# Other buffers for the dilated units' probabilities, GpSimd zeroing a value tile, and a new order around x's additions

## What was changed

The dilated probabilities used three pieces of 768 columns side by side in one area, and each overlapped the two dense buffers of 1,024 columns. Now the first of the three lies in `x_n2`, the other two at the starts of the two dense buffers, and their waits and zeroed ends follow. The zeros in rows 64 to 127 of the last value tile are written by GpSimd, after the row tiles are squared and its w_in slices are split; VectorE wrote them before. `LATE` is 28 where it was 30 (PAIRS is 21), the two additions of x stand ahead of VectorE's slices 27 and 28 where they stood ahead of 28 and 29, and the low halves of the new x ahead of slice 28 where they stood ahead of 30. TensorE transposes both halves of the new x before the second embedding product.

```diff
--- before.py
+++ after.py
@@ -131,7 +131,7 @@
 
 
 
-LATE = 30
+LATE = PAIRS + 7
 
 
 def in_pair(n):
@@ -271,11 +271,11 @@
             rope_tmp = alloc(st, "rope_tmp", [P, 2, 512])
             relb_r = alloc(st, "relb_split", [P, P], F32R)
         with ExitStack() as st:
-            probs = alloc(st, "probs", [P, max(2 * SEQ, 3 * PAD_A)])
+            probs = alloc(st, "probs", [P, 2 * SEQ])
         with ExitStack() as st:
             alloc(st, "probs_0", [P, SEQ])
             va_end = alloc(st, "VA_last", [HD, 512])
-        alloc(ctx, "place5", [P, max(2 * SEQ, 3 * PAD_A)])
+        alloc(ctx, "place5", [P, 2 * SEQ + P])
 
         with ExitStack() as st:
             tab_k = alloc(st, "tab_k", [P, 4, MT, HD // 2])
@@ -515,19 +515,22 @@
         def tiles_of(u):
             return TILES_A if u >= NB else MT
 
+        def dilated_probs(j):
+
+            return (x_n2, probs[:, 0:SEQ], probs[:, SEQ:2 * SEQ])[j][:, 0:PAD_A]
+
         def padded_of(u):
 
             if u < NB:
                 return probs[:, u % 2 * SEQ:u % 2 * SEQ + SEQ]
-            at = (u - NB) % 3 * PAD_A
-            return probs[:, at:at + PAD_A]
+            return dilated_probs((u - NB) % 3)
 
         def probs_of(u):
             return padded_of(u)[:, 0:keys_of(u)]
 
         def probs_before(u):
 
-            return u - 2 if u < NB + 2 else u - 3
+            return u - 2 if u < NB else u - 3
 
         def s_banks(u):
             b = 6 if u % 2 == 0 else 0
@@ -662,9 +665,11 @@
 
             def zero_pad(j):
 
-                if j < 2:
-                    gp.wait_ge(t_ready, 2 * (NB - 2 + j) + 2)
-                gp.memset(probs[:, j * PAD_A + KEYS_A:(j + 1) * PAD_A], 0.0).then_inc(pad_zero, 1)
+                if j:
+                    gp.wait_ge(t_ready, 2 * (NB - 3 + j) + 2)
+                else:
+                    gp.wait_ge(vb_lo, MT)
+                gp.memset(dilated_probs(j)[:, KEYS_A:PAD_A], 0.0).then_inc(pad_zero, 1)
 
             def split_slice(s):
                 slice_in(gp, s)
@@ -708,22 +713,26 @@
                 if by_pool(s):
                     split_slice(s)
 
+            gp.wait_ge(xn_sq, MT)
+            gp.wait_ge(w_lo_pool, KT)
+            gp.memset(VAT[HD:, LAST_M].bitcast(F32), 0.0).then_inc(va_zero, 1)
+            gp.wait_ge(va_zero, 1)
             gp.wait_ge(vb_lo, MT)
             for s in range(S_OUT, S_OUT + EARLY):
                 split_slice(s)
             for u in range(UNITS):
                 if u == NB - 1:
-                    zero_pad(0)
+                    zero_pad(1)
                 if u >= 2:
                     ot_add(u - 2)
                 if u % 4 == 3 and u >= 7:
                     gate_heads(u // 4 - 1)
                 if u == NB - 1:
-                    zero_pad(1)
+                    zero_pad(2)
                 if u % 4 == 3 and u < UNITS - 1:
                     divide_gate(u // 4)
                 if u == 0:
-                    zero_pad(2)
+                    zero_pad(0)
                 if u == 8:
                     split_p()
                 if u in SPLIT_AT:
@@ -1157,10 +1166,6 @@
                     tables()
                 if item_at(step) is not None and step != KT - 1:
                     item_low(item_at(step))
-                if step == KT + 5:
-
-                    dv.wait_ge(item_t, N_ITEMS)
-                    dv.memset(VAT[HD:, LAST_M].bitcast(F32), 0.0).then_inc(va_zero, 1)
                 if step in STATS and step:
                     row_stats(*STATS[step])
                 if step == KT:
@@ -1188,7 +1193,8 @@
                     dv.tensor_reduce(negmax[:, u:u + 1], s_banks(u), AX.X, ALU.min).then_inc(max_done, 1)
                     return
                 dv.wait_ge(u_in[h % BIASES], 16 * len(STRIP_RUNS) * (h // BIASES + 1))
-                dv.wait_ge(t_ready, 2 * probs_before(u) + 2)
+                if u > NB:
+                    dv.wait_ge(t_ready, 2 * probs_before(u) + 2)
                 row = U[:, h % BIASES, :]
                 bias = bass.AP(row.tensor, row.offset + KEYS_A - 1, [row.ap[0], [-1, KEYS_A]])
                 dv.tensor_tensor_reduce(out=probs_of(u), in0=s_banks(u)[:, 0:KEYS_A], in1=bias,
@@ -1260,11 +1266,10 @@
             for q in range(PAIRS, NS - S_OUT):
                 if q == PAIRS + 3:
                     yt_low(2)
-                if q == LATE - 2:
+                if q == LATE - 1:
                     add_x(0)
-                if q == LATE - 1:
+                if q == LATE:
                     add_x(1)
-                if q == LATE:
                     xn_low()
                 lo_slice(S_OUT + q)
             for i, (c, c0, c1, _) in enumerate(PARTS):
@@ -1428,7 +1433,7 @@
             def transpose_probs(u):
                 pe.wait_ge(exp_done, u + 1)
                 if u >= NB:
-                    pe.wait_ge(pad_zero, min(u - NB + 2, 3))
+                    pe.wait_ge(pad_zero, min(u - NB + 1, 3))
                 for b in range(2):
                     if u >= 1:
                         pe.wait_ge(pt_lo, 2 * (u - 1) + b + 1)
@@ -1556,9 +1561,10 @@
             pe.wait_ge(p_split, 1)
             pe.wait_ge(ot_out, UNITS)
             pe.wait_ge(y_read, UNITS // 4)
+            embed(0)
             for c in range(2):
-                embed(c)
                 transpose_xnew(c)
+            embed(1)
             for n, (c, c0, c1, _) in enumerate(PARTS):
                 for k in range(KT):
                     s = S_GATE + KT * c + k
```

## What the kernel has to compute

```
h = rms_norm(x, ln_g);  proj = h @ w_in
qa, ka, va, ga, qb, kb, vb, gb = split(proj)          # 8 dilated heads (a), 8 dense heads (b), 64 wide
qa, ka = rms_norm(qa) * scale, rms_norm(ka)
ya = mixture_of_dilations(qa, ka, va, rel_bias)       # three dilated bands, with a relative bias
qb, kb = rope(rms_norm(qb)) * scale, rope(rms_norm(kb))
yb = softmax(qb @ kb.T) @ vb                          # 2 key/value heads, 4 query heads each
y = concat([ya * silu(ga), yb * silu(gb)])
x = x + y @ w_out
x = x + (p @ w_ple) * sigmoid(x @ w_pgate)
```

## Baseline

| | |
|---|---|
| Times of three runs | 196.89, 197.29, 213.71 us (median 197.29) |
| The profiled execution: its own time | 196.93 us |
| The profiled execution: its span | 195.1 us, the slowest of 8 cores (194.0 to 195.1) |
| TensorE (PE) busy | 188.5 us (97%) |
| VectorE (DVE) busy | 151.7 us (78%) |
| ScalarE (ACT) busy | 132.8 us (68%) |
| GpSimd (POOL) busy | 69.1 us (35%) |
| Idle of TensorE put down to a wait | 1.5, 0.6, 0.6 and 0.2 us |

### Its profile

The page is one execution under the profiler, slowest core; times in us unless marked ns, Lnnn a source line. Parts: engine busy times, 40 slices in busy tenths (PEclk is TensorE's granted clock), DMA queues, the critical chain, the costliest instruction groups (busy, mean ns, idle before and its releaser), DMA issues.

```text
span 195.1 us, 3136 instructions; the slowest of 8 cores (194.0 to 195.1 us)
## 1 busy us (share of the span) xinstructions
PE 188.5 (97%) x1067; PEld 160.6 (82%) x1067; DVE 151.7 (78%) x272; ACT 132.8 (68%) x251; POOL 69.1 (35%) x97
## 2 busy tenths in 40 slices
PE   7999999999999999999999989999999999999992
PEld 3588888888999999977788867899998988878892
DVE  6369897812998899899899977898968975497841
ACT  5287767502978896896799626598988985753920
POOL 4000000042705520000000199999997997320000
PEclk9999999999999999999999999999999999999999
DMA  6999999999999989434111600279984823599111
GB/s 174 246 309 315 350 330 325 263 226 267 280 271 327 337 270 323 144 116 113 55 54 54 215 5 2 83 189 164 226 209 122 131 83 108 172 189 299 43 54 54
DMA packets 22527, 36.54 MB, mean 187 GB/s; under 512 B 2208, under 2 KB 9120, under 8 KB 22512
## 3 DMA queue, kind: packets, MB, share of 16 engines
q1 hardware_dynamic: 21360, 32.16, 58.3%
q10 hardware_dynamic: 1152, 4.19, 7.0%
HBM read 35.78 MB, written 0.57 MB: 186 GB/s over the span
## 4 chain that ended last, share of the span: by engine, by line
PE 61%; DVE 24%; POOL 6%; ACT 5%; issue 3%; ACTq 0%; POOLq 0%; DVEq 0%
PE ps L1281 12%; PE ps L1279 12%; PE ps L1280 12%; PE ps L1438 4%; PE ps L1454 4%; DVE KTA L1077 4%; PE ps L1326 4%; PE ps L1341 4%; DVE w_low L968 3%; PE ps L1406 2%; PE ps L1407 2%; DVE KTB L1077 1%; ACT w_high L741 1%; ACT KTA L810 1%; DVE VA L1179 1%
## 5 line engine op out<-in xcount | busy, mean ns | idle before, releaser
L1279 PE MATMUL ps<-w_high,hT 128*128 128x512 f32 (+1 forms) x166 | 58.7, 354 | 0.0
L1281 PE MATMUL ps<-w_low,hT 128*128 128x512 f32 (+1 forms) x166 | 57.9, 349 | 0.0
L1280 PE MATMUL ps<-w_high,hT 128*128 128x512 f32 (+1 forms) x166 | 57.9, 349 | 0.0
L968 DVE TENSOR_TENSOR w_low<-w_loaded,w_high 128x512 fp32r<-128x512 f32 x57 | 36.9, 689 | 9.5 <-ACT w_high L741 9.5
L741 ACT ACTIVATE w_high<-w_loaded 128x512 fp32r<-128x512 f32 x57 | 33.6, 624 | 14.1 <-PE ps L1281 5.7
L1281 PEld LDWEIGHTS ps<-w_low,hT 128*128 128x128 f32 x166 | 31.4, 189 | 4.1
L1279 PEld LDWEIGHTS ps<-w_high,hT 128*128 128x128 f32 x166 | 31.4, 189 | 4.0 <-DVE w_low L968 0.2
L1280 PEld LDWEIGHTS ps<-w_high,hT 128*128 128x128 f32 x166 | 31.4, 189 | 3.8
L672 POOL CAST w_high<-w_loaded 128x512 fp32r<-128x512 f32 (+1 forms) x17 | 9.2, 541 | 53.4 <-PE ps L1281 47.5
L1201 DVE TENSOR_TENSOR PT<-ps,PT 128x512 fp32r<-128x512 f32 (+1 forms) x32 | 18.4, 617 | 3.8 <-ACT PT L908 3.8
L673 POOL TENSOR_TENSOR w_low<-w_loaded,w_high 128x512 fp32r<-128x512 f32 (+1 forms) x17 | 20.7, 1219 | 1.4
(11 more groups left out here) (205 smaller groups left out, 376.3 us busy)
## 6 DMA issues: line engine op xcount, KB each, us to landing
w_loaded<-stream_d SPq DMA_DIRECT2D x48, 256.0 KB, 9.2
x_rows<-x_rows_d ACTq DMA_DIRECT2D x8, 512.0 KB, 7.3
hT_loaded<-stream_d SPq DMA_DIRECT2D x7, 512.0 KB, 11.5
w_loaded<-w_out_d SPq DMA_DIRECT2D x13, 256.0 KB, 2.8
w_loaded<-w_pgate_d SPq DMA_DIRECT2D x13, 256.0 KB, 3.6
U<-strip_scratch SPq DMA_DIRECT2D x8, 216.0 KB, 6.6
w_loaded<-stream_d SPq DMA_DIRECT2D x8, 128.0 KB, 10.2
U<-strip_scratch SPq DMA_DIRECT2D x8, 128.0 KB, 6.9
```

The lines of the kernel that those rows point to most:

```text
L968: dv.tensor_tensor(low(s), loaded(s), high(s).bitcast(F32), ALU.subtract).then_inc(w_lo_dve, 1)
L1279: pe.matmul(dst, lhs[0], rhs[0], start=first, stop=False, skip_group_check=skip)
L1280: pe.matmul(dst, lhs[1], rhs[0], start=False, stop=False, skip_group_check=skip)
L1281: return pe.matmul(dst, lhs[0], rhs[1], start=False, stop=last, skip_group_check=skip)
```

## Timing with the edit

Run time stayed within half a per cent, down by 0.37%.

The changed kernel took 196.53 us (median of 8 runs) against 196.99 us before (8 runs). Three of the 8 changed runs (with a granted clock of 0.86 on two cores) and one of the 8 before took 212.9 to 213.7 us, and the ratio leaves them out: it is 0.9963, with a 95% interval of 0.9951 to 0.9976. That is 0.73 us faster, where 1.17 us was forecast against the first median of 197.29.

A forecast was written before the change was run, and what follows sets the result against it. TensorE was taken as the limit from the start of attention to the first dilated units, GpSimd's own work as bounding the turn after; 0.25 + 0.92 = 1.17 us off 197.29 gave 196.1 us, between 195.2 and 197.4.

The forecast's parts named there:

- The turn from dense to dilated units: VectorE's 1.18 and 0.29 us waits go, GpSimd's idle before L688 ends; gain about 0.92 us, bounded by GpSimd's own work.
- Taking the zeros off VectorE: Start of attention, before the second dense unit's scores: gives TensorE only 0.25 us, since it is then itself the limit.
- the zeros cost nothing on an idle GpSimd: The last value tile's zeros move to a GpSimd idle for 40 us, at no cost there.
- The tail: TensorE runs without a gap; second addition ends by 178.0, TensorE reaches it at 178.6; counted zero.
- the feared stall of 0.7 us: Tail: second addition or low halves late, TensorE stalls about 0.7 us, GpSimd's backlog swallows the gain, giving 198.0 us.

## Looking back

### Why the time fell by 0.73 us and not by 1.17

The main cause of the gain is the new buffers of the dilated probabilities. In the kernel before, VectorE's bias-and-minimum of the first two dilated units waited 1.18 and 0.29 us for transposes of dense units, whose buffers it was to overwrite. The reciprocal behind them came late, and GpSimd stood idle 0.91 us ahead of the gate division, in a stretch where it otherwise works without a break from 111 to 160 us and where TensorE in the end waits for it. The times below are distances from a short VectorE copy at 81 us to TensorE's first output product. With the buffers alone changed this took 78.37 us instead of 79.31, 0.94 us less; with all else changed and the old buffers kept, 79.22 us, 0.09 us less.

- The turn from dense to dilated units was forecast to give 0.92 us, the idle time of GpSimd and not the 1.47 us of VectorE's waits. That was right: 0.94 us with the buffers alone. What bounds the stretch is GpSimd's own work, as forecast; putting its 0.95 us of zeros at the head of the stretch made the distance 0.77 us longer than in the changed kernel, with 0.27 us won back at 81 us.
- Taking the zeros off VectorE was forecast to give TensorE 0.25 us before the second dense unit's scores, and this was added to the 0.92 us. The stall did go (the scores start 0.23 us behind the product ahead of them, where it had been 0.48), but adding it was the step that failed. From there on the forecast took TensorE for the limit. It is GpSimd: it starts its unbroken stretch on VectorE's last low half of the dense values, ahead of the zeros and of that stall, and it does not wait for TensorE there. So its end does not move when TensorE gets on faster. With the zeros back on VectorE the stall returned, and the first output product came 0.18 us earlier in the median, not 0.25 us later. The margin is thin, though: in the changed kernel TensorE waits 0.15 us for GpSimd at the end of the stretch, and with the stall back three of eight cores no longer waited and had that product 0.13 to 0.22 us later than the others.
- That the zeros cost nothing on an idle GpSimd was also wrong. They ran from 81.28 to 82.23 us and a short VectorE instruction of 128x5 elements under them took 0.44 us instead of 0.17, on all cores. VectorE is on the critical path there, towards the low halves that GpSimd waits for. GpSimd's unbroken stretch began 0.32 us later behind VectorE's copy: 0.27 us by that instruction and 0.05 us by GpSimd's later start behind those low halves. With one wait more in front of the same zeros, some 2 us later, the instruction took 0.17 us and the distance was 0.27 us shorter.
- The sum: 0.94 us from the buffers, less 0.32 us by the late start of GpSimd, plus 0.14 us back within GpSimd's stretch (48.27 us in the changed kernel, 48.41 with the zeros back on VectorE) make 0.76 us, near the measured 0.73. The forecast had no term for the 0.14 us. It is the difference between a GpSimd cast that took 1.08 us instead of 0.61 with the zeros on VectorE, and a GpSimd subtraction that took 1.62 us instead of 1.29 with them on GpSimd. Both overlap the same VectorE instruction, by 0.60 and by 0.46 us; that the overlap holds GpSimd is inferred.
- The tail was forecast at zero. From the first output product to the end it took 34.26 us before and 34.28 after. The second addition ended at 176.82 and TensorE's eight transposes began at 177.32, so nothing waited, and the feared stall of 0.7 us did not come. TensorE ran there without a gap before and after.
- The range of 195.2 to 197.4 us held the time, and the mechanism that carries the gain was the one named. The size was too large by the 0.25 us that could not be added and by the loss of 0.32 us around 81 us; that it missed by only 0.44 us is in part luck, since the 0.14 us that nobody forecast made up for some of it.

### What to carry to other kernels

Before adding two gains, ask where each enters the path that sets the end: a gain at an engine that the bounding chain passes by is worth no more than the margin between the two, even if its stall is seen to vanish. An engine with a small busy share can bound a stage; look for a stretch without gaps whose start is released early and whose last result is awaited, and count what delays its start. Idle time of an engine is not free where its work meets, instruction by instruction, with a critical one on a neighbour; move it by a wait to where it meets nothing that it can hold.

### What the runs showed of the hardware

A GpSimd memset of 64x1024 float32 (0.95 us) held VectorE's `tensor_scalar` of 128x5 elements until it ended (0.44 us instead of 0.17). It held neither a one-column copy of 64 rows that ran within it (0.15 us, as without it) nor three subtractions of 128x512 with two SBUF inputs (1.90 us, as without it). The same zeros took VectorE 0.91 us.

GpSimd's instructions of 128x512 grew too where they overlapped a VectorE instruction of 64x512 with two SBUF inputs (`scalar_tensor_tensor`): a cast took 1.08 us instead of 0.61 on all eight cores of the kernel before, a subtraction 1.62 us instead of 1.29 on all eight of the changed one.
